# Four row buffers instead of eight for the gathered expert tables of a one-core transformer block

## The chip, the cores and the metric

The kernel runs on one core of one Trainium2 chip. The metric is device microseconds (us) of one execution. PE is TensorE, DVE is VectorE, ACT is ScalarE, POOL is GpSimd, SP is SyncE.

## The reference, cut to what matters

The whole computation is two transformer blocks on 256 tokens of width 2048, in float32. The change lies in one part of the first block, a retrieval layer with 16,384 experts. For each token and each of 8 heads, 16 experts are picked by their scores; each expert is one row of 2048 numbers in a table `expert_u` and one row in a table `expert_v`:

```
    def block(args):
        hx, ix, gx = args
        act = jax.nn.gelu(jnp.einsum('td,ted->te', hx, expert_u[ix]).astype(jnp.float32), approximate=False)
        return jnp.einsum('te,ted->td', (gx * act).astype(h.dtype), expert_v[ix])
```

So the layer reads 256 x 8 x 16 rows of 8 KB from each table, 537 MB in all, and does little arithmetic on each.

## The kernel before

The program is a chain of stages with a barrier between them. The stage that matters is `peer_experts` (from line 1099). The 256 tokens are two tiles of 128, one token per partition. A step is one head of one tile: 16 steps, n = 0 to 15, each with 16 experts, e = 0 to 15. One gather brings, for one e, the row of every token of the tile into one slot of a buffer: 128 rows of 8 KB, 1 MiB. There are 256 gathers of `u` rows and 256 of `v` rows; expert e uses slot `e % SLOTS`, and each slot has a semaphore of its own (`u_in[s]`, `v_in[s]`).

- POOL issues every gather, in program order (`step` in the gpsimd block, gathers at L1155). It alternates: u of step n+1, expert e, then v of step n, expert e. Before a u gather it waits until DVE has used the slot (`u_used`), before a v gather until PE has used it (`v_used`):

```
                    if u:
                        gp.wait_ge(u_used, n * TOPK + (TOPK + e + 1 - SLOTS))
                        gather("u", s, tile_next, e)
                    if v:
                        if not (first and e < SLOTS):
                            gp.wait_ge(v_used, n * TOPK + (e + 1 - SLOTS))
                        gather("v", s, 1 - tile_next, e)
```

  Ahead of each step it copies the row numbers of the step (`stage`, L1161). Ahead of all steps it gathers the 16 u rows of step 0 alone.
- DVE takes the dot product of each gathered u row with the token (L1211, called the product of expert e below). After the 16 products of a step it waits for ACT's gelu, multiplies in the gates (L1215), and then runs `select` for step n+2 (L1229 to L1252), some 40 small instructions. Only then does it come to the first product of step n+1. The selections end with step 13's, since there are 16 steps and two are selected ahead.
- ACT computes the gelu (L1274), an exponential in the middle of the selection (L1286), and after it the diagonal matrices of the weights (L1281), four buffers deep.
- PE multiplies each diagonal with the gathered v row and sums in PSUM (L1313).

The last step gathers v alone. After the stage the results are turned into columns (`po_y`, `xT`, from L1326).

Of the kernel before, what the change touches and what calls it, by code (L numbers as in the profile page):

```python
# [1101 lines left out]
def peer_experts(st, nc, t, banks, h2tm, scores, idxs, gates, con, xT, g2):  # L1102
# [4 lines left out]

    SLOTS = 8  # L1110
    N = E8 * IT
    own = ExitStack()
    u_in, v_in = con["u_rows_in"], con["v_rows_in"]

    def sb(name, shape, dt=F32):
        return own.enter_context(nc.sbuf_tensor(name, shape, dt))

    ub = sb("pe_u_rows", [P, SLOTS, D])
    vb = sb("pe_v_rows", [P, SLOTS, D])
    junk = sb("pe_junk", [P, D])  # L1120
# [17 lines left out]
    with st.stage() as (block, sem):  # L1138
# [5 lines left out]
        @block.sync  # L1144
        def _(sp):
            sp.dma_start(iota[:, :], t["c_iota"]).then_inc(iota_in, 16)
# [3 lines left out]
        def _(gp):  # L1150
            def gather(which, slot, tile, e):
                buf, table, sems = (ub, t["expert_u"], u_in) if which == "u" else (vb, t["expert_v"], v_in)

                gp.sem_inc(passed, 1)
                gp.indirect_dma_start(buf[:, slot, :], None, table, bass.IndirectOffsetOnAxis(ap=staged[which][:, tile, e:e + 1], axis=0)).then_inc(sems[slot], 16)  # L1155
# [8 lines left out]
            def step(n, i, i_next, tile_next, u=True, v=True, first=False):  # L1164
# [6 lines left out]
                for e in range(TOPK):  # L1171
                    s = e % SLOTS
# [8 lines that stand above are left out]
# [13 lines left out]
        def body_steps(eng, fn):  # L1194

            with eng.Fori(0, E8) as i:
                for tile in range(IT):
                    fn(i * 2 + tile, i, tile)

        @block.vector  # L1200
        def _(dve):
# [3 lines left out]
            def step(n, i, tile):  # L1205
                for e in range(TOPK):
                    s = e % SLOTS
                    dve.wait_ge(u_in[s], n * 32 + 16 * (e // SLOTS + 1))
                    if e > 0 or not (isinstance(n, int) and n == 0):
                        dve.wait_ge(u_used, n * TOPK + e)  # L1210
                    nc.vector.scalar_tensor_tensor(out=junk[:, :], in0=ub[:, s, :], scalar=1.0, in1=h2tm[:, tile, :], op0=ALU.mult, op1=ALU.mult,  # L1211
                                                   accum_out=dots[:, tile, e:e + 1]).then_inc(u_used, 1)

                dve.wait_ge(gelu_done, n + 1)
                nc.vector.tensor_tensor(wts[:, tile, :], wts[:, tile, :], gates[:, tile, bass.ds(i * TOPK, TOPK)], ALU.mult).then_inc(weights_done, 1)  # L1215
# [44 lines left out]
            for tile in range(IT):  # L1260
                step(tile, 0, tile)
                select(2 + tile, 1, tile)
            with dve.Fori(1, E8 - 1) as i:
                for tile in range(IT):
                    step(i * 2 + tile, i, tile)
                    select(i * 2 + (2 + tile), i + 1, tile)
            for tile in range(IT):
                step(N - 2 + tile, E8 - 1, tile)
# [34 lines left out]
        @block.tensor  # L1303
        def _(pe):
            pe.wait_ge(zeroed, 8)

            def step(n, i, tile):
                for e in range(TOPK):
                    s = e % SLOTS
                    pe.wait_ge(v_in[s], n * 32 + 16 * (e // SLOTS + 1))  # L1310
                    pe.wait_ge(diag_done, n * TOPK + (e + 1))
                    for b in range(4):
                        mm = nc.tensor.matmul(banks[4 * tile + b][:, :], diag[:, e % 4, :], vb[:, s, b * 512:(b + 1) * 512], start=False, stop=False,  # L1313
                                              skip_group_check=True)
                    mm.then_inc(v_used, 1)

            body_steps(pe, step)
# [882 lines left out]
def consts(nc, st, ctx, t):  # L2200
    ident = ctx.enter_context(nc.sbuf_tensor("ident", [P, P], F32))
    ones = ctx.enter_context(nc.sbuf_tensor("ones", [P, P], F32))
    with st.stage() as (block, sem):
        const_in = sem("const_in")

        @block.sync
        def _(sp):
            sp.dma_start(ident[:, :], t["c_ident"]).then_inc(const_in, 16)
            sp.dma_start(ones[:, :], t["c_ones"]).then_inc(const_in, 16)
            sp.wait_ge(const_in, 32)  # L2210
    return {"ident": ident[:, :], "ones": ones[:, :]}
# [97 lines left out]
def peer_block(st, nc, t, banks, con, xT, modc2):  # L2309
    with ExitStack() as own:  # L2310
        def sb(name, shape, stack=own, dt=F32):
            return stack.enter_context(nc.sbuf_tensor(name, shape, dt))

        idxs = sb("peer_idx", [P, IT, P], dt=U32)
        gates = sb("peer_gates", [P, IT, P])
        h2tm = sb("h2_rows", [P, IT, D])
        scores = sb("peer_scores", [P, IT, 16, NKEYS])
        with ExitStack() as s1:
            h2 = sb("h2_cols", [P, KT, T], s1)
            norm_columns(st, nc, "n2", banks, xT, h2, t["norm2_w"], con, gain_of=modc2[:, 32:48], shift=modc2[:, 16:32])  # L2320
            qT = sb("peer_q", [P, KT, T], s1)
            with ExitStack() as s2:
                parts = (sb("h2_top", [P, KT, T], s2), sb("h2_rest", [P, KT, T], s2))
                stream_gemm(st, nc, "pq", t["w_pq"], [dict(kind="fm", n=16, cols=T, rhs=lambda s, k: parts[s][:, k, :], evac=plain(nc, qT))],
                            gemm_buffers(sb, "pq", s2), banks, operand=(h2, *parts, quarters()))
            peer_scores(st, nc, t, banks, qT, h2, h2tm, scores, con)
        peer_experts(st, nc, t, banks, h2tm, scores, idxs, gates, con, xT, modc2[:, 48:64])


def program(nc, t, out):  # L2330
    with ExitStack() as ctx:
        banks = [ctx.enter_context(nc.psum_tensor(f"bank{i}", [P, 512], F32)) for i in range(8)]
        st = Stages(nc)

        software = {f"{rows}_rows_in": [ctx.enter_context(nc.semaphore(f"{rows}_rows_in{s}")) for s in range(n)]
                    for rows, n in (("mod", 2), ("u", 8), ("v", 8))}
        con = {**consts(nc, st, ctx, t), **software}
        modc2 = ctx.enter_context(nc.sbuf_tensor("modc2", [P, 64], F32))
        xT = ctx.enter_context(nc.sbuf_tensor("xT", [P, KT, T], F32))
        first_mixer(st, nc, t, banks, con, xT, modc2)  # L2340
        peer_block(st, nc, t, banks, con, xT, modc2)
        norm_columns(st, nc, "nf1", banks, xT, xT, t["final_norm_w"], con)
        layer_ab(st, nc, t, banks, con, xT)
        layer_c(st, nc, t, banks, con, xT)
        norm_columns(st, nc, "nf2", banks, xT, xT, t["final_norm_g_2"], con)
        with st.stage() as (block, sem):
            stored = sem("out_stored")

            @block.sync
            def _(sp):  # L2350
                sp.dma_start(out, xT[:, :, :]).then_inc(stored, 16)
                sp.wait_ge(stored, 16)
# [86 lines left out]
def build(nc, i):  # L2439
    import numpy as np  # L2440
    arrays = {n: np.ascontiguousarray(a) for n, a in layout(i).items()}
    t = {n: nc.dram_tensor(f"in_{n}", a.shape, mybir.dt.from_np(a.dtype), kind="ExternalInput").ap() for n, a in arrays.items()}
    out = nc.dram_tensor("out_cols", (P, KT, T), F32, kind="ExternalOutput").ap()
    program(nc, t, out)
    return {f"in_{n}": a for n, a in arrays.items()}
# [12 lines left out]
```

## Time and profile before

| | us |
|---|---|
| three timed runs | 4562.82, 4555.73, 4557.66 |
| their median | 4557.66 |
| span of the profiled execution, first to last instruction | 4561.6 |
| expert stage in it, first gather issued to last matmul ended | 1621.1 to 2919.6 |

The profiled execution has no time of its own beside its span; the span lies 3.9 us above the median and 1.2 us below the slowest run. Times of trace rows are counted from the start of the span. A row of the timeline gives the start, the duration, the engine and the line, and in brackets how long the engine had been idle and what released it.

### The profile page before, as it was taken

The numbers are of one execution on the slowest core, as the hardware profiler recorded it, in microseconds if no ns is written. First come the engines' busy times: TensorE is split into PE (matmuls) and PEld (weight loads), VectorE is DVE, ScalarE is ACT, GpSimd is POOL, SyncE is SP. The second block draws the span as 40 slices with busy tenths as digits, with TensorE's granted clock in tenths as the row PEclk, the third lists the DMA queues.
The fourth block names the chain that finished last, engine by engine and source line by source line (L and its number), as shares of the span: only waits on it lengthen the run. The fifth ranks groups of instructions, "written<-read, shape, count | busy, mean of one in ns | idle before, by whom it ended". The sixth has DMA issues, their size and how long they took to land. (4 is left out here: it accounts for less than half of the span.)

```text
span 4561.6 us, 45344 instructions
## 1 busy us (share of the span) xinstructions
PE 3329.2 (73%) x16896; PEld 2412.5 (53%) x16896; DVE 2863.1 (63%) x3275; ACT 527.0 (12%) x1070; POOL 1087.5 (24%) x790
## 2 busy tenths in 40 slices
PE   6899993768989837777777777889966879211188
PEld 1788662448988812323323232488744879210088
DVE  6763326658875585656566564166554584999955
ACT  0200002311101001111111110100031001100010
POOL 0100003011000065554545554000020070233140
PEclk9899995879999969999999999889965999555599
DMA  8573210028743479999999999455401444000143
GB/s 321 224 269 112 100 49 5 2 79 333 275 166 129 157 319 421 421 422 422 422 422 422 422 422 421 171 184 190 144 10 36 139 157 147 10 0 0 41 162 111
DMA packets 138076, 942.11 MB, mean 207 GB/s; under 512 B 17626, under 2 KB 23002, under 8 KB 24699
## 3 DMA queue, kind: packets, MB, share of 16 engines
q0 software_dynamic: 82944, 604.02, 32.4%
q1 hardware_dynamic: 55044, 336.98, 20.8%
q8 instruction: 48, 0.79, 0.1%
q14 instruction: 40, 0.33, 0.0%
HBM read 938.84 MB, written 2.10 MB: 206 GB/s over the span
## 5 line engine op out<-in xcount | busy, mean ns | idle before, releaser
L1313 PE MATMUL bank<-pe_v_rows,pe_diag 128*128 128x512 f32 x2048 | 959.4, 618 | 357.2 <-DMA pe_v_rows<-in_expert_v,pe_staged_v 214.4
L1313 PEld LDWEIGHTS bank<-pe_v_rows,pe_diag 128*128 128x128 f32 x2048 | 385.1, 196 | 930.9 <-issue 595.9
L1211 DVE SCALAR_TENSOR_TENSOR pe_junk<-pe_u_rows,h_rows 128x2048 f32<-128x2048 f32 x256 | 586.8, 2292 | 459.3 <-DMA pe_u_rows<-in_expert_u,pe_staged_u 448.3
L1155 POOL DMA_INDIRECT pe_v_rows<-in_expert_v,pe_staged_v x256 | 319.7, 1249 | 369.0 <-PE bank L1313 305.3
L1155 POOL DMA_INDIRECT pe_u_rows<-in_expert_u,pe_staged_u x256 | 340.8, 1331 | 228.5 <-DVE pe_junk L1211 134.6
L169 PE MATMUL bank<-h_top,b_top 128*128 128x256 f32 x1024 | 293.1, 286 | 39.6 <-DVE b_rest L237 39.5
L169 PE MATMUL bank<-h_rest,b_top 128*128 128x256 f32 x1024 | 292.4, 286 | 0.0
L169 PE MATMUL bank<-h_top,b_rest 128*128 128x256 f32 x1024 | 292.3, 285 | 0.0
L169 PEld LDWEIGHTS bank<-h_top,b_top 128*128 128x128 f32 x1024 | 199.5, 195 | 40.3 <-DVE b_rest L237 40.3
L1972 PE MATMUL bank<-ss_x,s_c_mat 128*32 128x256 f32 x256 | 24.4, 562 | 258.5 <-DVE c_ug L2037 196.4
L169 PEld LDWEIGHTS bank<-h_rest,b_top 128*128 128x128 f32 x1024 | 199.4, 195 | 0.0
L169 PEld LDWEIGHTS bank<-h_top,b_rest 128*128 128x128 f32 x1024 | 199.3, 195 | 0.0
L235 DVE CAST in_top<-in_ring 128x2048 fp32r<-128x2048 f32 x48 | 58.8, 1224 | 217.1 <-PE bank L195 132.3
L1281 ACT ACTIVATE pe_diag<-ident,pe_weights 128x128 f32<-128x128 f32 x256 | 97.7, 399 | 786.4 <-PE bank L1313 781.0
L169 PE MATMUL bank<-h_top,in_top 128*128 128x256 f32 (+1 forms) x512 | 173.2, 338 | 11.2 <-DVE in_rest L237 11.2
L169 PE MATMUL bank<-h_rest,in_top 128*128 128x256 f32 (+1 forms) x512 | 173.0, 338 | 0.0
L169 PE MATMUL bank<-h_top,in_rest 128*128 128x256 f32 (+1 forms) x512 | 172.9, 338 | 0.0
L169 PE MATMUL bank<-gelu_top,c_top 128*128 128x256 f32 x512 | 147.7, 289 | 26.3 <-DVE c_rest L237 26.3
L169 PE MATMUL bank<-h_top,c_top 128*128 128x256 f32 x512 | 146.5, 286 | 27.6 <-DVE c_rest L237 27.6
L237 DVE TENSOR_TENSOR c_rest<-c_ring,c_top 128x2048 fp32r<-128x2048 f32 x64 | 163.8, 2559 | 2.2
L235 DVE CAST c_top<-c_ring 128x2048 fp32r<-128x2048 f32 x64 | 92.3, 1442 | 109.7 <-PE bank L169 109.7
L1972 PEld LDWEIGHTS bank<-ss_x,s_c_mat 128*32 128x32 f32 x256 | 12.9, 152 | 271.3 <-DVEq L2056 261.6
(469 smaller groups left out, 7666.6 us busy)
## 6 DMA issues: line engine op xcount, KB each, us to landing
ab_ring<-in_w_ab SPq DMA_DIRECT2D x56, 1024.0 KB, 4.9
in_ring<-in_w_in_a SPq DMA_DIRECT2D x48, 1024.0 KB, 4.9
mod_ring<-in_w_mod SPq DMA_DIRECT2D x32, 1024.0 KB, 7.4
v_rows<-in_w_mod POOLq DMA_DIRECT2D x32, 1024.0 KB, 5.5
b_ring<-in_w_in_gates SPq DMA_DIRECT2D x32, 1024.0 KB, 4.9
k_cols<-in_w_mod POOLq DMA_DIRECT2D x32, 1024.0 KB, 5.1
c_ring<-in_w_c_in SPq DMA_DIRECT2D x32, 1024.0 KB, 4.9
b_ring<-in_w_branches SPq DMA_DIRECT2D x16, 1024.0 KB, 4.8
```

The lines of the kernel that those rows point to most:

```text
L169: mm = nc.tensor.matmul(banks[s][:, half * n:(half + 1) * n], fast(weights), fast(seg["rhs"](b, k)), start=(j == 0 and m == 0), stop=(j == ...
L235: nc.vector.tensor_copy(fast(top[:, s % 2, :]), ring[:, s % slots, :]).then_inc(topped, 1)
L237: nc.vector.tensor_tensor(fast(rest[:, s % 2, :]), ring[:, s % slots, :], top[:, s % 2, :], ALU.subtract).then_inc(split_done, 1)
L1155: gp.indirect_dma_start(buf[:, slot, :], None, table, bass.IndirectOffsetOnAxis(ap=staged[which][:, tile, e:e + 1], axis=0)).then_inc(sems ...
L1211: nc.vector.scalar_tensor_tensor(out=junk[:, :], in0=ub[:, s, :], scalar=1.0, in1=h2tm[:, tile, :], op0=ALU.mult, op1=ALU.mult, accum_out= ...
L1281: nc.scalar.activation(diag[:, e % 4, :], con["ident"], ACT.Copy, scale=wts[:, tile, e:e + 1]).then_inc(diag_done, 1)
L1313: mm = nc.tensor.matmul(banks[4 * tile + b][:, :], diag[:, e % 4, :], vb[:, s, b * 512:(b + 1) * 512], start=False, stop=False, skip_group ...
L1972: mm = nc.tensor.matmul(out, c_mat[:, s, 4 * tile + r, :], x[:, q % 2, s, 4 * (tile % 4) + r, :], start=(s == 0), stop=(s == 1))
```

## The change

Both row buffers, `ub` and `vb`, have four slots instead of eight. Each slot is used four times in a step instead of twice, so the counts that a semaphore has reached at the start of step n grow from 32n to 64n. No instruction is added, removed or moved; the waits on `u_used` and `v_used` come from `SLOTS` and ask for a use four gathers back instead of eight.

```
-    SLOTS = 8
+    SLOTS = 4
...
-                    dve.wait_ge(u_in[s], n * 32 + 16 * (e // SLOTS + 1))
+                    dve.wait_ge(u_in[s], n * 64 + 16 * (e // SLOTS + 1))
...
-                    pe.wait_ge(v_in[s], n * 32 + 16 * (e // SLOTS + 1))
+                    pe.wait_ge(v_in[s], n * 64 + 16 * (e // SLOTS + 1))
...
-                    for rows, n in (("mod", 2), ("u", 8), ("v", 8))}
+                    for rows, n in (("mod", 2), ("u", 4), ("v", 4))}
```

## Rows read from the trace of the kernel before

**Rows 1.** The page: span, and the granted clock and DMA in 40 slices.

```profile
span 4561.6 us, 45344 instructions
DMA  8573210028743479999999999455401444000143
GB/s 321 224 269 112 100 49 5 2 79 333 275 166 129 157 319 421 421 422 422 422 422 422 422 422 421 171 184 190 144 10 36 139 157 147 10 0 0 41 162 111
```

**Rows 2.** Stretches of the expert stage: busy us of each engine, clock, DMA share, GB/s.

```profile
1621.00:1631.00 10.00, 0.00 (x0) 0.00 (x0) 9.10 (x37) 1.50 (x2) 7.72 (x8) 0.50 0.81 295
1631.00:1641.00 10.00, 0.00 (x0) 0.00 (x0) 9.38 (x14) 0.00 (x0) 4.58 (x3) 0.50 1.01 425
1671.00:2858.00 1187.00, 899.10 (x1909) 358.97 (x1910) 706.36 (x1111) 132.86 (x297) 624.25 (x511) 0.96 1.01 422
```

**Rows 3.** Waits in the expert stage: who waited for whom, us, times, longest.

```profile
DVE pe_junk L1211 <- DMA pe_u_rows<-in_expert_u,pe_staged_u: 448.3, 171, 3.6
POOL pe_u_rows L1155 <- DVE pe_junk L1211: 134.6, 13, 11.1
```

**Rows 4.** DVE's timeline from the last product of one step into the next.

```profile
2221.31 2.29 DVE L1211 SCALAR_TENSOR_TENSOR pe_junk<-pe_u_rows,h_rows 128x2048 f32<-128x2048 f32 x1 [2.66 <-DMA pe_u_rows<-in_expert_u,pe_staged_u]
...
2236.25 0.23 DVE L1252 TENSOR_SCALAR peer_gates<-se_best,se_total 128x16 f32 x1
2237.24 2.29 DVE L1211 SCALAR_TENSOR_TENSOR pe_junk<-pe_u_rows,h_rows 128x2048 f32<-128x2048 f32 x1 [0.75 <-DVE peer_gates L1252]
...
2241.79 0.08 DVE L1211 DVE_READ_ACCUMULATOR pe_junk<-pe_u_rows,h_rows 128x1 f32 x1
...
2251.12 2.29 DVE L1211 SCALAR_TENSOR_TENSOR pe_junk<-pe_u_rows,h_rows 128x2048 f32<-128x2048 f32 x1 [2.25 <-DMA pe_u_rows<-in_expert_u,pe_staged_u]
```

**Rows 5.** POOL's timeline over the same boundary.

```profile
2228.30 0.94 POOL L1155 DMA_INDIRECT pe_v_rows<-in_expert_v,pe_staged_v  x1 [2.65 <-PE bank L1313]
2240.34 2.33 POOL L1155 DMA_INDIRECT pe_u_rows<-in_expert_u,pe_staged_u  x1 [11.11 <-DVE pe_junk L1211]
2242.98 2.03 POOL L1155 DMA_INDIRECT pe_v_rows<-in_expert_v,pe_staged_v  x1 [0.30 <-issue]
```

**Rows 6.** PE's timeline over the same boundary, and at the stage's end.

```profile
2223.80 3.69 PE L1313 MATMUL bank<-pe_v_rows,pe_diag 128*128 128x512 f32 x8 [1.28 <-DMA pe_v_rows<-in_expert_v,pe_staged_v]
2232.50 19.85 PE L1313 MATMUL bank<-pe_v_rows,pe_diag 128*128 128x512 f32 x40 [5.01 <-ACT pe_diag L1281]
...
2860.96 58.63 PE L1313 MATMUL bank<-pe_v_rows,pe_diag 128*128 128x512 f32 x136 [1.28 <-DMA pe_v_rows<-in_expert_v,pe_staged_v]
```

**Rows 7.** POOL's timeline in step 0.

```profile
1621.10 1.03 POOL L1155 DMA_INDIRECT pe_u_rows<-in_expert_u,pe_staged_u  x1 [0.92 <-POOL pe_staged_u L1161]
...
1627.51 0.94 POOL L1155 DMA_INDIRECT pe_u_rows<-in_expert_u,pe_staged_u  x1 [0.30 <-issue]
...
1635.81 2.40 POOL L1155 DMA_INDIRECT pe_u_rows<-in_expert_u,pe_staged_u  x1 [4.85 <-DVE pe_junk L1211]
...
1652.94 2.10 POOL L1155 DMA_INDIRECT pe_u_rows<-in_expert_u,pe_staged_u  x1 [0.30 <-issue]
...
1659.93 2.35 POOL L1155 DMA_INDIRECT pe_u_rows<-in_expert_u,pe_staged_u  x1 [0.83 <-POOL pe_staged_v L1161]
```

**Rows 8.** DVE's timeline: first and last product of step 0, first of step 1.

```profile
1632.70 2.29 DVE L1211 SCALAR_TENSOR_TENSOR pe_junk<-pe_u_rows,h_rows 128x2048 f32<-128x2048 f32 x1
...
1668.77 2.29 DVE L1211 SCALAR_TENSOR_TENSOR pe_junk<-pe_u_rows,h_rows 128x2048 f32<-128x2048 f32 x1
...
1683.85 2.29 DVE L1211 SCALAR_TENSOR_TENSOR pe_junk<-pe_u_rows,h_rows 128x2048 f32<-128x2048 f32 x1 [0.21 <-DVE peer_gates L1252]
```

**Rows 9.** Gathers, issue to landing: all of them, that of 1627.5, the last.

```profile
DMA to landing us min/median/max: 7.6/33.8/36.8
...
DMA to landing us min/median/max: 12.9/12.9/12.9
...
DMA to landing us min/median/max: 7.7/7.7/7.7
```

**Rows 10.** Gather queue from 1600 to 2858.38, start of the last product: packets, MB, share.

```profile
q0 software_dynamic: 71469, 520.51, 99.5%
```

## The prediction

> **What bounds the kernel now.** I read the page's 40 slices first: from slice 15 to 25 the DMA engines are at 9 tenths or more and move 421 or 422 GB/s, and nowhere else does that rate last [rows 1]. That is the expert stage. Cut into stretches, it shows a DMA share of 1.01 and 422 GB/s over 1187 us without a break, while PE is busy for 899 us of it and DVE for 706 [rows 2]. So the stage lasts as long as its 512 gathers take to be moved, and every microsecond in which the gather queue is empty is added to the end. The waits say the same: DVE waited 448 us for u rows [rows 3]. POOL, which issues the gathers, waits too, but ahead of a full queue; its 13 waits for DVE before u gathers (12 at step boundaries and one in step 0) sum to 134.6 us, up to 11.1 each, and cost nothing today, as the DMA share shows.
>
> **One gather's time.** The product of expert 15 of a step starts when its u row lands, at 2221.31, and that of expert 5 of the next step also waits for its landing, at 2251.12 [rows 4]. Between them lie 12 gathers (v15, then u0, v0 to u5): 29.81 / 12 = 2.484 us each.
>
> **The change, part by part.** No instruction is added or removed, so nothing is to be costed but the waits. With four slots each gather waits for a use four gathers back of its own table, and at most 8 gathers are under way instead of 16.
>
> *Inside a step: nothing.* A slot comes round every 4 pairs, 8 x 2.484 = 19.9 us. A u slot needs the time from issue to landing, call it L, and 3.1 us from the start of the product to POOL's next gather (2237.24 to 2240.34) [rows 4, 5]; a v slot needs L, PE's 3.69 us, and 0.81 us from the end of that to POOL's gather at 2228.30 [rows 5, 6]. With L at 7 to 9 us for a queue that is nearly empty (below), that is 10 to 14 us of 19.9: the queue stays filled, 6 us ahead or more. The median L of 33.8 us [rows 9] is mostly time behind other gathers.
>
> *At a step's boundary: the cover runs out.* Put t = 0 at the start of product 15, 2221.31. DVE then does L1215 and the selection and starts the next product at 2237.24, t = 15.93 [rows 4]; POOL is released at 2240.34, t = 19.03 [rows 5]. Today that gather is u8; with four slots it is u4, since u4 needs the slot of u0, and u0's product comes only after the selection. POOL issues in order, so v4 stands behind it, though PE has been at v0 since t = 11.2 [rows 6]. What is left for the DMA engines at t = 0 is v15 and u0, v0, u1, v1, u2, v2, u3, v3: 9 gathers. All are issued in time: the last, v3, waits for v15, which lands at t = 2.5, is used by 6.2 and lets POOL go at 7.0 (2228.30) [rows 5, 6]. They end at 9 x 2.484 = 22.36, and u4 would be due at 24.84. It comes at 19.03 + L. So the boundary costs L - 5.81. Today 17 gathers are left instead of 9, so nothing shows.
>
> *How large L is after a drained queue.* No row shows exactly this, so bounds. Floor: the first gather is issued at 1621.10 [rows 7], and the first 10 us from 1621 moved 2.95 MB, which at the 425 GB/s that follow takes 6.94 us [rows 2]; as if data began 2.96 us after the issue. With 2.47 us to move 1.05 MB that is 5.4, with nothing for the landing itself. Next: the sixth gather, issued at 1627.51, lands 12.9 us later at 1640.4 [rows 7, 9]; five gathers earlier is 1628.0, so 6.9 for the first. The last gather of the stage took 7.7 [rows 9], with a little queue left. I take 6.9, from the empty queue. To this comes POOL itself. The gather at 2240.34 lasts 2.33 us instead of 0.94 and ends at 2242.67, 0.8 to 0.9 us after the end of the product that runs beside it (2241.79 and 0.08) [rows 4, 5]. u4 will be issued at the same place beside the same products, so I add 1.4, bounds 0 and 1.4. L = 8.3; a boundary costs 2.5 us, from 0 (L of 5.4) to 3.3 (7.7 + 1.4). A second reading puts the upper end higher: at 2858.38 the queue had moved 520.51 MB [rows 10], while the 495 gathers up to the u row that has just landed (256 u, 239 v) are 519.05. The engines are on average 1.46 MB or 3.5 us past a landing, and drain so much earlier: 19.03 + 2.96 + 1.4 - (22.36 - 3.46) = 4.5.
>
> The Trainium skill, SBUF — State Buffer, section "SBUF: two separate sides", says that GpSimd cannot write a gather's descriptors while DVE runs an instruction that holds the port they share. By that rule the 1.4 us belong to the data's path; without them a boundary would cost 1.1 instead of 2.5 and 13 of them 14 us instead of 33. The rows of POOL above agree with the rule in the length of the instruction, and no row shows an empty queue behind it.
>
> *Which boundaries.* Selections follow steps 0 to 13. After step 14 the next product follows at once. So 14 boundaries, of which the first is special.
>
> *Step 0.* Its u gathers go out alone. u4 waits for the first product, which waits for the second selection, and is issued at 1635.81 as u8 is now [rows 7, 8]. It lands at 1635.81 + 8.3 = 1644.1 where the queue would have brought it at 1628.0 + 9.94 = 1637.9: 6.2 us. u8 and u12 then come one cycle of 3.1 + 8.3 = 11.4 us after the one before, against 9.94: 1.5 each, 2.9. From u15's issue to the first of step 1 POOL takes 1652.94 to 1659.93, 7.0 us, with the copies of the row numbers between [rows 7]; so that gather is issued 3.1 + 7.0 = 10.1 after product 11 starts and lands at 18.4, where 11.4 + 2.5 = 13.9 was due: 4.5. Sum 13.6; bounds 4.8 (copies and gathers unhindered, L of 5.4) and 15.3 (L of 9.1). The first boundary then costs nothing more: the gathers left end at 2.5 + 4.5 + 7 x 2.484 = 24.4, the next is due at 26.9, and with the gap of 15.08 us there [rows 8] it comes at 15.08 + 3.1 + 8.3 = 26.5.
>
> *The end.* From 2860.96 PE works through the last 17 v rows without a break, 58.63 / 17 = 3.45 us each [rows 6]. Four slots come round in 13.8 us and need 7.7 + 3.45 + 0.81 = 12.0. Nothing, with 1.8 us to spare.
>
> *Sum.* 13 x 2.5 + 13.6 = 46 us. The profiled span of 4561.6 becomes 4608; the median lies 3.9 below that span, so 4557.7 + 46 = 4604.
>
> **Rivals.**
>
> *The queue holds just long enough* (not slower). If a gather lands within 5.8 us of a free queue, u4 is there when v3 ends, and boundaries cost nothing. For it: the floor of 5.4 from the bytes, and that only 2.5 us per boundary are at stake. Against: the first and last gathers' 6.9 and 7.7. Its time is 4557.7 plus step 0 at 4.8 to 8, so 4562 to 4566. It decides at L = 6.0, where 13 x 0.2 and some 6.5 us of step 0 make 0.2% (9.1 us, about what a measurement of this kernel can tell from no change).
> The Trainium skill, DMA: Bandwidth & Descriptors, section "Anatomy of one DMA — SWDGE (gpsimd) path", gives a gather 2.0 us plus its bytes at 436 GB/s. That is an estimate of 4.4 us for 1 MiB, and by it this rival would be the result. The last gather's 7.7 us [rows 9] disagrees with that.
>
> *POOL's whole wait shows.* If the gathers left at t = 0 were gone by 7.0, when POOL begins to wait, each boundary would cost up to 19.0 - 7.0 = 12 us: 13 x 12 + 13.6 = 170, so 4727. It needs the queue to be short inside the steps already; the 6 us or more to spare there speak against it.
>
> *The slots bound every step.* If 33.8 us were what a gather needs in itself, four slots would come round in 33.8 + 3.1 = 36.9 us instead of 19.9, 17 us more on each of 4 rounds in 16 steps: 1088 us, 5646. The landings that fall to 7.7 as the queue empties speak against it.
>
> *Faster* would need a shallower queue to move more than 422 GB/s; no row shows it, and the stretch with the fewest gathers under way has 295 [rows 2].
>
> **How the numbers follow.** Forecast 0.78, its own range 4572 to 4632 (13 x 0.5 + 8 at the low end, 13 x 4.5 + 15.3 = 74 at the high one). Queue holds 0.13; whole wait 0.05; slots bound 0.02; faster 0.02. So slower by over 0.2% 0.85, within 0.13, faster 0.02. The range goes from 4566, in the midst of what the first rival leaves, to 4637: the upper 4631.5 and the 5 us by which one run lay above the median.
>
> **What the profile after would show.** DMA share a little under 1.0 from step 1 on, with holes of some 2 to 4 us every 80 us, right after POOL's wait for DVE; DVE waiting for u4 of a step at about t = 27, where today it runs five products in a row and waits for u5; POOL's gathers inside a step landing in 14 to 18 us instead of 34; PE's last run still near 58.6 us. I would be wrong if the DMA share stayed at 1.01 (L below 5.8), if the holes were over 5 us (the queue shorter at t = 0 than 9 gathers), or if DVE waited longer at e of 5 to 15 too (slots bound).

## The result, and the profile after

The changed kernel takes 4600.72 us in the median of 4 runs (4590.17 to 4607.54), against 4556.69 for the kernel before (4 runs, 4554.05 to 4562.82): 44 us slower, ratio 1.0089, 95% interval 1.0073 to 1.0105. The forecast was 4604.

The page of the changed kernel: its span, and the DMA share and rate in 40 slices.

```profile
span 4597.7 us, 45400 instructions
DMA  8573210029644389999999999645400444000043
GB/s 332 222 255 127 91 40 5 2 85 367 249 172 147 109 337 412 403 413 406 404 412 403 413 411 413 245 162 185 165 12 19 154 142 158 11 0 0 28 171 112
```

The slices of the expert stage are still at 9 tenths, but where [rows 1] has 421 or 422 GB/s in each, these have 403 to 413. A tenth hides it; the rate shows it. The same over the whole stage, as a stretch from the start of step 1's gathers to the last product (busy us of PE, its weight loads, DVE, ACT, POOL, then clock, DMA share, GB/s):

```profile
1671.00:2899.00 1228.00, 914.61 (x1909) 363.91 (x1910) 706.57 (x1111) 132.88 (x297) 611.48 (x509) 0.95 1.00 409
```

PE and DVE are busy for the same time as in [rows 2] within 2%; the stretch is longer because less is moved in each us: 409 / 422 is 0.969.

DVE's timeline over the boundary between steps 7 and 8, the one of [rows 4]: the product of expert 15, then experts 0, 3, 4, 5 and 6 of the next step.

```profile
2244.47 2.29 DVE L1211 SCALAR_TENSOR_TENSOR pe_junk<-pe_u_rows,h_rows 128x2048 f32<-128x2048 f32 x1 [2.66 <-DMA pe_u_rows<-in_expert_u,pe_staged_u]
...
2260.39 2.29 DVE L1211 SCALAR_TENSOR_TENSOR pe_junk<-pe_u_rows,h_rows 128x2048 f32<-128x2048 f32 x1 [0.75 <-DVE peer_gates L1252]
...
2267.39 2.29 DVE L1211 SCALAR_TENSOR_TENSOR pe_junk<-pe_u_rows,h_rows 128x2048 f32<-128x2048 f32 x1
2270.45 2.29 DVE L1211 SCALAR_TENSOR_TENSOR pe_junk<-pe_u_rows,h_rows 128x2048 f32<-128x2048 f32 x1 [0.76 <-DMA pe_u_rows<-in_expert_u,pe_staged_u]
2277.17 2.29 DVE L1211 SCALAR_TENSOR_TENSOR pe_junk<-pe_u_rows,h_rows 128x2048 f32<-128x2048 f32 x1 [4.41 <-DMA pe_u_rows<-in_expert_u,pe_staged_u]
2282.70 2.29 DVE L1211 SCALAR_TENSOR_TENSOR pe_junk<-pe_u_rows,h_rows 128x2048 f32<-128x2048 f32 x1 [3.23 <-DMA pe_u_rows<-in_expert_u,pe_staged_u]
```

The gap from expert 15 to expert 0 is 15.92 us, as before. DVE now waits for u4, at t = 26.0 after the start of product 15, where 24.84 was its turn. Then two more landings come late: u5 6.72 us after u4 and u6 5.53 after u5, where 4.97 is the pace. From u6 on it is 4.93 to 4.98 again.

POOL's timeline over the same boundary.

```profile
2251.47 0.94 POOL L1155 DMA_INDIRECT pe_v_rows<-in_expert_v,pe_staged_v  x1 [2.65 <-PE bank L1313]
2263.50 2.33 POOL L1155 DMA_INDIRECT pe_u_rows<-in_expert_u,pe_staged_u  x1 [11.09 <-DVE pe_junk L1211]
2266.13 2.03 POOL L1155 DMA_INDIRECT pe_v_rows<-in_expert_v,pe_staged_v  x1 [0.30 <-PE bank L1313]
```

v3 goes out at t = 7.0 and u4 at t = 19.03, to the hundredth as in [rows 5]; only now the gather that waits is u4, not u8. What the queue does meanwhile, in stretches of 1 us:

```profile
2263.00:2264.00 1.00, 1.00 (x4) 0.49 (x3) 1.00 (x1) 0.00 (x0) 0.50 (x1) 1.00 1.04 434
2264.00:2265.00 1.00, 1.00 (x4) 0.46 (x3) 1.00 (x2) 0.00 (x0) 1.00 (x1) 1.00 0.69 287
2265.00:2266.00 1.00, 1.00 (x3) 0.38 (x2) 0.96 (x3) 0.19 (x1) 0.82 (x1) 1.00 0.22 90
2266.00:2267.00 1.00, 1.00 (x4) 0.48 (x3) 1.00 (x1) 0.21 (x1) 0.87 (x1) 1.00 0.75 115
2267.00:2268.00 1.00, 1.00 (x4) 0.47 (x3) 0.96 (x3) 0.00 (x0) 1.00 (x1) 1.00 0.67 254
2268.00:2269.00 1.00, 1.00 (x3) 0.38 (x2) 1.00 (x1) 0.00 (x0) 0.69 (x2) 1.00 1.04 442
```

The rate falls in the microsecond from 2264, t = 19.5, and is back at 2268: the hole. In four microseconds 746 KB were moved instead of some 1690, 2.2 us of transfer lost. Behind the hole the rate falls once more:

```profile
2274.00:2282.00 8.00, 5.22 (x13) 2.10 (x12) 2.30 (x2) 0.40 (x1) 6.47 (x6) 1.00 0.99 361
2282.00:2290.00 8.00, 5.05 (x12) 1.73 (x10) 4.60 (x4) 0.80 (x2) 5.71 (x5) 1.00 1.01 426
```

For 8 us the engines count as busy (a share of 0.99) and move 361 GB/s instead of 422, another 1.2 us. Hole and slow stretch together are the 3.4 us by which this step is longer than it was before (from product 0 of step 8 to that of step 9: 82.46 us against 79.08).

How much a boundary costs in all is read from the starts of product 0 of step 2 and of step 14, twelve steps apart. Before:

```profile
1758.70 2.29 DVE L1211 SCALAR_TENSOR_TENSOR pe_junk<-pe_u_rows,h_rows 128x2048 f32<-128x2048 f32 x1 [0.43 <-DVE peer_gates L1252]
...
2713.92 2.29 DVE L1211 SCALAR_TENSOR_TENSOR pe_junk<-pe_u_rows,h_rows 128x2048 f32<-128x2048 f32 x1 [0.37 <-DVE peer_gates L1252]
```

After:

```profile
1767.02 2.29 DVE L1211 SCALAR_TENSOR_TENSOR pe_junk<-pe_u_rows,h_rows 128x2048 f32<-128x2048 f32 x1 [0.43 <-DVE peer_gates L1252]
...
2753.43 2.29 DVE L1211 SCALAR_TENSOR_TENSOR pe_junk<-pe_u_rows,h_rows 128x2048 f32<-128x2048 f32 x1 [0.37 <-DVE peer_gates L1252]
```

955.22 / 12 = 79.60 us a step before, 986.41 / 12 = 82.20 after: 2.60 a boundary. Below, this mean time of a step is called the period. The first two steps, from product 0 of step 0 to product 0 of step 2, took 126.00 us before (1632.70 to 1758.70) and 139.85 after (1627.17 to 1767.02): 13.85 more.

The last PE run is what it was in [rows 6], to the hundredth:

```profile
2902.00 58.63 PE L1313 MATMUL bank<-pe_v_rows,pe_diag 128*128 128x512 f32 x136 [1.28 <-DMA pe_v_rows<-in_expert_v,pe_staged_v]
```

From the first product to the first result column (L1340, 2925.12 before and 2966.16 after) the stage lasts 1292.42 us before and 1338.99 after, 46.57 more. The spans of the two profiled executions differ by 36.1 only, because this one reached the stage 5.5 us sooner and took 5.0 us less behind it, in stages that the change doesn't touch; the 44 us of the runs are the better sum.

### The profile page after: what moved, and what is told of

Its sections match the earlier page's. It is cut to its first block and busy times, and to the rows that moved or that the text cites. A ratio compares the mean times of both kernels' runs of the same rounds, so it can differ in the third digit from the quotient of the medians.

```text
span 4597.7 us, 45400 instructions
## 1 busy us (share of the span) xinstructions
PE 3341.4 (73%) x16896; PEld 2414.5 (53%) x16896; DVE 2860.8 (62%) x3275; ACT 527.3 (11%) x1070; POOL 1073.0 (23%) x790
## 5 line engine op out<-in xcount | busy, mean ns | idle before, releaser
L1313 PE MATMUL bank<-pe_v_rows,pe_diag 128*128 128x512 f32 x2048 | 975.0, 626 | 388.2 <-DMA pe_v_rows<-in_expert_v,pe_staged_v 239.3
```

## The experiments

Two theories were set against each other. Theory A is the prediction's: at a boundary the selection holds u0's slot, POOL stands at u4, the queue runs dry. Theory B: fewer gathers under way make each stretch slower, in proportion. No kernel leaves work out. Ratios are to the kernel before, run on the same chip: 4560.13 us for the first four, 4561.34 for the last four.

| kernel | median us | ratio, 95% interval | period | steps 0 and 1 |
|---|---|---|---|---|
| before | 4556.69 | | 79.60 | 126.00 |
| four slots (the change) | 4600.72 | 1.0089, 1.0073 to 1.0105 | 82.20 | 139.85 |
| u 8, v 4 | 4563.71 | 1.0011, 1.0001 to 1.0021 | 79.66 | 130.49 |
| u 4, v 8 | 4603.80 | 1.0102, 1.0085 to 1.0119 | 81.94 | 138.10 |
| 4 slots, selection split | 4570.27 | 1.0025, 1.0015 to 1.0036 | 79.60 | 137.25 |
| 4 slots, v issued first | 4605.01 | 1.0108, 1.0092 to 1.0125 | 82.15 | 141.14 |
| 4 slots, selection longer | 4631.18 | 1.0153, 1.0136 to 1.0170 | 84.33 | 143.62 |
| 8 slots, selection longer | 4561.78 | 1.0000, 0.9990 to 1.0009 | 79.67 | 128.32 |
| 4 slots, selection split smaller | 4576.48 | 1.0036, 1.0022 to 1.0050 | 79.57 | 137.22 |
| 2 slots | 5043.89 | 1.1055, 1.1036 to 1.1073 | 109.07 | 188.65 |

Periods and the last column are read as above, from the starts of product 0 of steps 0, 2 and 14 in each trace. Product 0 of step 2 follows DVE's gap at once, so where a kernel changes the gap the last column holds that change as well: 4.1 us less with the selection split, 2.2 less with it split smaller, 2.3 more with it longer. Without it these kernels lose 15.3 (split), 13.4 (split smaller), 15.3 (longer, four slots) and 0.0 us (longer, eight slots) in steps 0 and 1, and four slots lose 13.85.

**Which table's slots.** The slots of the two tables were given numbers of their own, SU and SV, in the buffers, the slot of a gather, its wait, and the counts (16 x 16 / SU in a step). First eight for u and four for v:

```
-    SLOTS = 4
+    SU, SV = 8, 4
...
-                        gp.wait_ge(u_used, n * TOPK + (TOPK + e + 1 - SLOTS))
-                        gather("u", s, tile_next, e)
+                        gp.wait_ge(u_used, n * TOPK + (TOPK + e + 1 - SU))
+                        gather("u", e % SU, tile_next, e)
```

> Eight slots for u, four for v: 12 gathers under way instead of 16 or 8. Theory A (the queue drains while the selection holds u0's slot): POOL's next blocked gather is v4, released when PE is done with v0 at about 16 us after product 15, with a gather needing 5.5 us from an empty queue; it lands before its turn, so the period of a step is back to 79.6 us (steps 2 to 13) and the time within 5 us of before, 4557 to 4562. Theory B (fewer gathers under way make every stretch slower, in proportion): half of the loss stays, about 4579, period 80.9.

The other way round, `SU, SV = 4, 8`:

> Four slots for u, eight for v: also 12 under way. Theory A: the v slots that are added stand behind the blocked u4 in POOL's order and are never used at a boundary, so nothing comes back: 4594 to 4608, period 82.2. Theory B: about 4579, period 80.9, as with the other table.

Both have at most 12 gathers under way, and they differ by 40 us. With eight for u the period is back at 79.66 and 3.6 us are left, as A expected, and its steps 0 and 1 (4.5 us more than before) hold them; with eight for v the time and the period are those of four slots. B, which cannot tell them apart, falls. The stretch from 1700 to 2850 with eight for u:

```profile
1700.00:2850.00 1150.00, 869.96 (x1848) 346.53 (x1846) 676.66 (x1047) 127.56 (x284) 561.20 (x492) 0.97 1.01 421
```

and with eight for v:

```profile
1700.00:2850.00 1150.00, 867.97 (x1800) 345.55 (x1800) 662.18 (x1038) 125.58 (x279) 597.43 (x480) 0.95 1.00 410
```

**Taking length from the gap.** With four slots, the front part of the selection becomes a function of its own, run between products 7 and 8 of the step before, where DVE waits for rows:

```
+                    if early and e == 7:
+                        early()
...
-            def select(n, i, tile):
+            def find(n, i, tile):
...
+            def select(n, i, tile):
                 link(nc.vector.tensor_tensor(cand[:, :, :], top[:, 0, :].unsqueeze(2).broadcast_to([P, TOPK, TOPK]),
...
-                    step(i * 2 + tile, i, tile)
+                    step(i * 2 + tile, i, tile, lambda: find(i * 2 + (2 + tile), i + 1, tile))
```

> Four slots each; the first part of the selection (4.3 us of small DVE instructions, up to the cast of the indices) is run between products 7 and 8 of the step before, where DVE waits for rows anyway. Theory A: u4 is released 4.3 us earlier, 14.7 us after product 15, lands at about 21.6 where 24.8 is its turn, so the boundary costs nothing: period 79.6, and only the loss of steps 0 and 1 stays: 4567 to 4573. Theory B: nothing changes against four slots, 4601, period 82.2.

The period is 79.60, that of eight slots, and the stretch from 1700 to 2850 moves 422 GB/s again:

```profile
1700.00:2850.00 1150.00, 855.22 (x1850) 333.23 (x1849) 675.36 (x1049) 127.96 (x285) 573.91 (x490) 1.00 1.01 422
```

10 us are left in the runs (7 to 16 by the interval). In the trace the stage is 15.3 us longer than before from its first product to its last (1240.93 against 1225.67), and all of that is lost by product 15 of step 1. So the boundaries' loss hangs on the length of DVE's gap, not on the number of slots as such.

Then only the first half of that part (2.3 us) was moved, the rest put back at the head of `select`:

> Four slots each; only 2.3 us of the selection are moved between products 7 and 8. Theory A with a plain hole: u4 came 1.1 us late in the trace, so moving its release by 2.3 us fills the hole and the period is 79.6, 4568 to 4572. Theory A with a slow refill (the two gathers after u4 are late because POOL's gathers run beside products and the queue is nearly empty, 1.5 us): some of it stays, 0.4 to 1.5 a boundary, period 80.0 to 81.1, 4574 to 4588. Theory B: 4601.

Period 79.57: moving 2.3 us fills the hole, and the slow stretch goes with it. The time alone would not tell the two readings apart: it is 15.1 us above before, the upper end of the first reading's 11 to 15. Steps 0 and 1 account for 13.4; the rest is within the interval.

**Adding length to the gap.** One DVE instruction of product size at the end of each selection between steps, first with four slots, then with eight:

```
+                if more:
+                    link(nc.vector.tensor_tensor(junk[:, :], h2tm[:, 0, :], h2tm[:, 1, :], ALU.mult))
```

> Four slots each, with one DVE instruction of 128 by 2048 numbers (2.3 us, its result is not used) added at the end of each of the 14 selections that lie between steps. Theory A: the hole grows by what is added, 2.4 us at each of 14 boundaries: period 84.6, 4600.7 + 34 = 4635. Theory B: the number of gathers under way is the same and DVE has idle time, so 4601, period 82.2.

> Eight slots each, with the same added DVE instruction. Theory A: 17 gathers (42 us) are left at the boundary, u8 is released at 21.4 and lands at 28, so nothing shows: 4557, within 5 us, period 79.6. If the DVE gap costs in itself, whatever the slots: 4557 + 34 = 4591.

With four slots the period grows by 2.13 and the ratio from 1.0089 to 1.0153; with eight nothing moves, though DVE's gap is as much longer (18.24 us at the same boundary). Expected were 2.4 a step; the traced stage grew by 29 us (1338.99 to 1367.99) of the 34. Most of the other 5 is the 2.13 at each boundary instead of 2.4, and 1 us that steps 0 and 1 did not lose. With four slots, the change itself and three of these kernels give the loss of a boundary by the length of the gap at step 7: 11.70 and 13.60 us nothing, 15.92 us 2.60, 18.24 us 4.73.

**POOL's order.** With four slots, the v gather of a pair is put ahead of the u gather:

```
+                    if v:
+                        if not (first and e < SV):
+                            gp.wait_ge(v_used, n * TOPK + (e + 1 - SV))
+                        gather("v", e % SV, 1 - tile_next, e)
                     if u:
...
-                    if v:
```

> Four slots each; POOL issues v before u in each pair instead of after it. Theory A: v4 is released by PE at about 16 us after product 15 and no longer stands behind u4; it fills part of the hole, so u4 comes about 1.1 us late as before but the two gathers behind it are not late as well: a boundary costs 1 to 1.6 instead of 2.6, period 80.6 to 81.2, time 4580 to 4588. Theory B: as many gathers under way as before, so 4601, period 82.2.

The time didn't move, against what A was read to say. POOL's timeline shows why; product 15 starts at 2250.44 here.

```profile
2253.86 0.94 POOL L1155 DMA_INDIRECT pe_u_rows<-in_expert_u,pe_staged_u  x1 [0.30 <-issue]
2268.03 1.45 POOL L1155 DMA_INDIRECT pe_v_rows<-in_expert_v,pe_staged_v  x1 [13.24 <-PE bank L1312]
2269.79 2.03 POOL L1155 DMA_INDIRECT pe_u_rows<-in_expert_u,pe_staged_u  x1 [0.30 <-issue]
```

v4 goes out at t = 17.6, not 16, and u4 behind it at 19.35. PE came to v0 at 2261.64 only, since ACT makes the diagonals after the selection's exponential (2261.18), and ACT's next diagonal, which waits for PE to be done with v0, started at 2267.26. And with v15 ahead of u15, only 8 gathers are left at t = 0, not 9: v4 is due at 22.4. It landed 6.1 us after its issue, at t = 23.7, and u4 8.1 us after its own, at 27.4. From 2268 to 2272 the queue moved 193 and then 283 GB/s, so the hole begins earlier, and by the period it costs as much. That was missed in the expectation, not in the mechanism.

**Two slots.**

> Two slots each. Theory A: 5 gathers are left at a boundary, u2 comes at 26 where 14.9 is its turn: 11 us a boundary; inside a step a slot must come round in 9.94 us and needs 5.5 (6.9 beside a product) plus 3.1 for u, 5.5 plus 4.5 for v, so it is about at its limit and loses 0 to 1.5 us on each of 8 rounds: period 91 to 104, time 4557 + 13 x 11 + 16 x 0 to 12 + 30, 4730 to 4920. Theory B: twice the loss or a little more, 4645 to 4690.

5044, beyond what either theory gave. At two slots the slots bound each step too, as the prediction's third rival has it, and more than was allowed for: all pairs inside step 7 but the first take 4.9 to 8.5 us, where the queue alone takes 4.97, and the stage moves 307 GB/s:

```profile
1700.00:2850.00 1150.00, 727.54 (x1336) 286.46 (x1336) 511.13 (x833) 96.04 (x214) 402.30 (x359) 0.86 0.82 307
```

## Why the prediction was right, step by step

**The bound, and nothing inside a step: right.** From expert 7 on the pairs take 4.9 to 5.0 us in every step from 2 to 14 but one (5.7 once in step 2). The median gather now lands in 15.1 us, where 14 to 18 was foretold.

**The boundary: the mechanism is shown; its size was right by luck, through two errors that cancel.** Place and release were right to the hundredth (t = 19.03). The price was built as L - 5.81 with L = 6.9 + 1.4 = 8.3. Measured:

```profile
DMA to landing us min/median/max: 5.5/5.5/5.5
...
DMA to landing us min/median/max: 6.8/6.8/6.8
```

The first is the first gather of the stage, with an empty queue and no product beside it; the v gathers of the last step from 2906.5 on give 5.4 to 5.9 too. The second is u4 at 2263.50; u4 of step 0, issued beside products at 1630.28, after the gather ahead of it had landed (1629.6), took 7.0. So the 1.4 us that POOL loses beside a product are on the data's path: 6.8 and 7.0 against 5.5. The Trainium skill, SBUF — State Buffer, section "SBUF: two separate sides", says that GpSimd cannot write the descriptors of a DMA while DVE is in an instruction of its 2-port mode, and names an fp32 `tensor_copy`; these rows agree, with a product in its place; in which mode a product runs, no run here shows. But the 6.9 under the 1.4 was too long. The step that failed is going back five gathers from the sixth gather's landing at 2.484 us each: the first gathers of a stage come further apart than that. After, the first lands at 1621.1 and the second, issued at 1616.96 with 7.7 us to its landing, at 1624.7, 3.6 later.

The Trainium skill, DMA: Bandwidth & Descriptors, section "Anatomy of one DMA — SWDGE (gpsimd) path", with its 2.0 us and the bytes at 436 GB/s gives an estimate of 4.4 for this gather. The measured 5.5 is 1.1 longer, and nearer to that than to my 6.9.

With L = 6.8 the formula gives 1.0 us, and u4 is late by just about that (26.0 against 24.84). The rest, which the prediction had at nothing, comes with u5 and u6: another 1.75 and 0.56 at this boundary, 3.4 in all, where the mean of twelve is 2.60. The queue's bytes at three landings, in packets, MB and share since 1600: product 15 (2244.47), u4 (2270.42), u5 (2277.14).

```profile
q0 software_dynamic: 34515, 251.44, 95.7%
...
q0 software_dynamic: 35895, 261.43, 95.6%
...
q0 software_dynamic: 36260, 264.16, 95.7%
```

Up to those rows 239, 249 and 251 gathers of 1.0486 MB were asked for: 250.61, 261.10 and 263.19 MB. The engines are ahead of a landing by 0.83 MB (2.0 us), then 0.33 (0.8), then 0.97 (2.3). With a full queue a landing lags the mean engine by about 2 us; u4, after the hole, lags by 0.8 only and so looks almost punctual, and the next pair pays the lag back. The price of a hole is therefore to be taken in bytes, not at the first landing: here 2.2 us in the hole and 1.2 in the slow stretch behind it. Why busy engines move less there was not tested; beside products POOL issues the gathers 2.3 to 3.1 us apart until 2273.86, so the queue stays short. The prediction had the reading in bytes too, as its upper end of 4.5. With the lag of 2.0 that is there it is 3.0, for a hole that measured 2.2; the last product's 3.46, taken from one place, was part of what made it too high. The slow stretch is in neither.

**Which boundaries: right.** 13 x 2.5 = 33 was foretold; steps 2 to 13 cost 12 x 2.60 = 31.2, and step 14 another 1.55 (71.37 against 69.82). Step 15, without a selection ahead of it, costs nothing (74.61 from its first to its last product, against 74.64).

**Step 0 and the first boundary: the sum right,** 13.6 against 13.85, **but its parts were not, and that is luck too.** Counted from the issue of the first gather, u5 of step 0 landed at 19.3 us before (1627.51 and 12.9) and at 24.1 after (its product starts at 1639.77): 4.9 late, where 6.2 was foretold for u4 and what follows it. By u15 it is 9.4 us (44.1 and 53.5; foretold 9.1), more being lost on the way than the two terms of 1.5. Then the first gather of step 1 landed 4.5 us after u15 (1663.92 and 9.8, against product 15 at 1669.17), not 7.0, so that some 11.4 us were lost ahead of the first boundary instead of 13.6. And since the gathers left there came earlier than foretold, they also ended earlier, and this boundary, foretold as free, ran dry like the others:

```profile
1688.00:1693.00 5.00, 5.00 (x13) 2.28 (x12) 4.79 (x5) 0.40 (x1) 4.39 (x3) 1.00 0.81 290
1693.00:1706.00 13.00, 10.79 (x24) 4.01 (x22) 5.47 (x7) 1.43 (x4) 10.87 (x8) 1.00 0.99 386
```

Against 422 GB/s that is 2.7 us of transfer, which makes up for what the terms of step 0 had too much.

**The end: right,** 58.63 us in both, and 66.74 and 66.75 from the last product to the first result column.

**The rivals.** The queue that holds long enough fell with the hole at 2264; its condition, L under 5.8, is met by a gather with no product beside it (5.5), not by u4 (6.8). POOL's whole wait (12 us a boundary) and the slots that bound each step at four didn't happen; at two slots the latter did.

**Slips in the working, without weight.** By its own terms the upper bound of step 0 with L of 9.1 is 16.0, not 15.3. The slices at 421 or 422 GB/s are ten, 15 to 24 counted from 0, not eleven. And the DMA share, named as the sign to watch, fell from 1.01 to 1.00 only: the engines count as busy in the slow stretches, so the rate is the better sign.

## What to carry to other kernels

The depth of a ring of buffers is to be sized by the longest time in which its user does something else, not by the mean pace: gathers left in the queue when the user turns away, times the pace, against the gap plus the release plus one latency of an empty queue. Here four slots are too few for the table whose user pauses and eight are enough, while four for the other table cost about 0.1%. And 2.3 us of the pause, moved to where the user waits anyway, buy back what four slots lose at the boundaries behind the first; what they lose in steps 0 and 1 stays. An issuing engine that works in order stands at the first blocked transfer, so free slots behind it (u 4, v 8) buy nothing.

## What the runs showed of the hardware that was not expected

A gather of 1 MiB from an empty queue lands 5.4 to 5.9 us after POOL takes it up, not 7 to 8; beside a DVE product it is 6.8 to 7.0. Behind a drained queue the engines were busy for 8 us (a share of 0.99) while they moved 361 GB/s instead of 422. With a full queue its landing lags the bytes that the queue has moved by about 2 us, and after a hole by 0.8.
